# Hybrid encoder layer on eight cores: order of the second q tile, the steps' sums and the B tiles' SiLU

**Profiler page.** One profiled execution on the slowest core, in us unless ns is written; L12 is line 12 of the kernel. 1 busy time (PEld: TensorE's weight loads), 2 busy tenths in 40 slices (PEclk: granted clock), 3 DMA queues, 4 the chain that ended last, 5 costly groups with the idle time before them and its releaser, 6 DMA issues.

```text
span 620.3 us, 10209 instructions; the slowest of 8 cores (615.6 to 620.3 us)
## 1 busy us (share of the span) xinstructions
PE 578.4 (93%) x3968; PEld 539.9 (87%) x3968; DVE 457.3 (74%) x868; ACT 327.4 (53%) x587; POOL 104.0 (17%) x59
## 2 busy tenths in 40 slices
PE   2999989899998999999899989989999999999994
PEld 2888879799998999999797779979899999999993
DVE  2888958665858567495996777776977777777775
ACT  4856293536345363454738786666444444444444
POOL 1452224233140412314152100000000000000000
PEclk9999989999999999999999978989999999999999
DMA  8611312312123121212335107753566665555631
GB/s 232 222 34 35 102 37 71 111 35 52 41 57 103 58 47 46 58 37 66 126 111 167 40 1 221 208 150 102 172 197 178 198 190 181 178 192 180 200 105 69
DMA packets 26128, 71.53 MB, mean 115 GB/s; under 512 B 2480, under 2 KB 9952, under 8 KB 26080
## 3 DMA queue, kind: packets, MB, share of 16 engines
q1 hardware_dynamic: 22972, 68.75, 36.9%
q10 hardware_dynamic: 3108, 2.13, 1.2%
HBM read 69.79 MB, written 1.08 MB: 114 GB/s over the span
## 4 chain that ended last, share of the span: by engine, by line
PE 67%; DVE 15%; ACT 10%; issue 3%; POOL 2%; DMA 1%; SPq 0%; DVEq 0%; ACTq 0%; POOLq 0%
PE bank L524 15%; PE bank L526 15%; PE bank L525 15%; DVE working L1409 4%; PE bank L923 3%; PE bank L924 3%; PE bank L925 3%; PE bank L793 2%; PE bank L672 2%; DMA inputs<-x 1%; PE bank L696 1%; ACT normalised_rounded L968 1%; POOL weights_rounded L1837 1%; ACT weights_rounded L968 1%; DVE working L1356 1%
## 5 line engine op out<-in xcount | busy, mean ns | idle before, releaser
L524 PE MATMUL bank<-normalised_rounded,weights_rounded 128*128 128x344 f32 (+4 forms) x480 | 158.7, 331 | 17.4 <-DVE normalised_rounded L1349 13.6
L525 PE MATMUL bank<-normalised_rounded,weights_rounded 128*128 128x344 f32 (+4 forms) x480 | 153.7, 320 | 0.0
L526 PE MATMUL bank<-normalised_rounded,weights_rounded 128*128 128x344 f32 (+4 forms) x480 | 153.6, 320 | 0.0
L968 ACT CAST normalised_rounded<-normalised 128x1024 fp32r<-128x1024 f32 (+1 forms) x82 | 82.5, 1007 | 77.2 <-PE bank L526 51.1
L1341 DVE TENSOR_TENSOR normalised_rounded<-normalised,normalised_rounded 128x1024 fp32r<-128x1024 f32 (+1 forms) x82 | 95.8, 1169 | 22.7 <-ACT normalised_rounded L968 22.5
L524 PEld LDWEIGHTS bank<-normalised_rounded,weights_rounded 128*128 128x128 f32 x480 | 92.3, 192 | 22.2 <-issue 13.3
L1837 POOL TENSOR_TENSOR weights_rounded<-weights,weights_rounded 128x1024 fp32r<-128x1024 f32 x26 | 63.7, 2449 | 193.2 <-ACT weights_rounded L968 193.2
L524 PE MATMUL bank<-inputs_rounded,normalised_rounded 128*128 128x258 f32 (+1 forms) x336 | 95.2, 283 | 0.0
L525 PEld LDWEIGHTS bank<-normalised_rounded,weights_rounded 128*128 128x128 f32 x480 | 92.3, 192 | 3.1
L526 PE MATMUL bank<-inputs_rounded,normalised_rounded 128*128 128x258 f32 (+1 forms) x336 | 94.7, 282 | 0.0
L526 PEld LDWEIGHTS bank<-normalised_rounded,weights_rounded 128*128 128x128 f32 x480 | 92.1, 192 | 2.7
(11 more groups left out here) (247 smaller groups left out, 1027.2 us busy)
## 6 DMA issues: line engine op xcount, KB each, us to landing
normalised<-w_gu SPq DMA_DIRECT2D x44, 512.0 KB, 4.5
weights<-w_proj SPq DMA_DIRECT2D x32, 512.0 KB, 3.7
normalised<-w_down_rows SPq DMA_DIRECT2D x22, 512.0 KB, 4.2
normalised<-w_out_tiles SPq DMA_DIRECT2D x16, 384.0 KB, 4.7
inputs<-x SPq DMA_DIRECT2D x6, 688.0 KB, 13.6
working<-sums_by_head ACTq DMA_DIRECT2D x6, 346.7 KB
working<-bias SPq DMA_DIRECT2D x8, 192.0 KB, 3.5
working<-bias SPq DMA_DIRECT2D x8, 144.0 KB, 2.2
```

The source lines that it names most:

```text
L524: mm(out, hi_w, hi, start=first, stop=False)
L525: mm(out, hi_w, lo, start=False, stop=False)
L526: return mm(out, lo_w, hi, start=False, stop=last)
L968: copy(unit_hi(u), unit_raw(u)).then_inc(S["hi_split"], 1)
```

**Timings so far.**

- median of 3 runs: 623.32 us (621.81 to 623.65)
- profiled execution, its own time: 622.13 us
- its span, slowest core: 620.3 us
- spans of the eight cores: 615.6 to 620.3 us
- PE busy: 578.4 us (93%)
- DVE busy: 457.3 us (74%)
- ACT busy: 327.4 us (53%)
- POOL busy: 104.0 us (17%)
- chain that ended last, by engine: PE 67%, DVE 15%, ACT 10%

**Computes.**

```python
proj = h @ w_in                      # q, k, v, z, xBC and the raw steps dt
xbc = silu(depthwise_conv(xbc, conv_w, conv_b))      # width 5; x, B and C
dt = softplus(dt_raw + dt_bias)
da = dt * -exp(a_log)
a_cs = cumsum(da)                    # within a chunk, for each of two directions
decay = exp(where(lower, a_cs[l] - a_cs[s], -inf))
y_diag = (C B^T * decay) @ (x * dt)
states = B^T @ (exp(a_cs[-1] - a_cs) * x * dt)       # passed on from chunk to chunk
```

**Modification.** TensorE projects the second q tile ahead of the steps' sums, and the first C tile ahead of the sums' transpose. ScalarE applies SiLU to the second B tile directly behind the copies of the sums, and takes their exponentials and the logarithm behind the centre tap of the first C tile. The weights of the first C tile and of the first x tile are split sooner, and GpSimd makes the low half of the former. VectorE scales and convolves the first C tile ahead of its products with the exponentials and the subtraction that sets `qs_ready`.

```diff
--- before.py
+++ after.py
@@ -113,13 +113,13 @@
 
 def lo_on_vector(u):
     kind, i, _ = UNITS[u]
-    return kind == "down" or (kind, i) in (("conv", 1), ("conv", 2), ("conv", X0 + 4), ("z", 2), ("z", 4), ("z", 6)) or u >= U_BACK
+    return kind == "down" or (kind, i) in (("conv", 1), ("conv", X0 + 4), ("z", 2), ("z", 4), ("z", 6)) or u >= U_BACK
 
 
 
 JOBS = [("conv", t, p) for p in range(3) for t in range(2)]
-JOBS += [("k", 0, 0), ("k", 0, 1), ("q", 0, 0), ("k", 1, 0), ("k", 1, 1)] + [("bt", 0, p) for p in range(3)]
-JOBS += [("q", 1, 0), ("cst", 0, 0), ("conv", 2, 0)] + [("bt", 1, p) for p in range(3)] + [("conv", 3, 0)]
+JOBS += [("k", 0, 0), ("k", 0, 1), ("q", 0, 0), ("k", 1, 0), ("k", 1, 1), ("q", 1, 0)] + [("bt", 0, p) for p in range(3)]
+JOBS += [("conv", 2, 0), ("cst", 0, 0)] + [("bt", 1, p) for p in range(3)] + [("conv", 3, 0)]
 for _j in range(NX):
     JOBS += [("conv", X0 + _j, 0)] + ([("xw", _j - 1, 0)] if _j else []) + ([("yt", _j - 2, 0)] if _j > 1 else [])
     _vt = _j // 2 - (_j % 2 == 0) if _j % 2 else None
@@ -582,7 +582,7 @@
             project("q", 0, 0)
             for p in range(2):
                 project("k", 1, p)
-
+            project("q", 1, 0)
 
             pe.wait_ge(S["da_ready"], 1)
 
@@ -615,12 +615,11 @@
                     m.then_inc(S["job_done"], 1)
 
             turned_b(0)
-            project("q", 1, 0)
+            project("conv", 2, 0)
             n = JOB["cst", 0, 0]
             bank_free(n)
             pe.wait_ge(S["cs_copied"], 1)
             turn(turning(n)[0:96, 0:P], at(CSR, 96), ident).then_inc(S["job_done"], 1)
-            project("conv", 2, 0)
             turned_b(1)
             project("conv", 3, 0)
 
@@ -1087,19 +1086,21 @@
                     act.wait_ge(S["dt_abs"], 1)
                     activate(at(U_, N_DT), at(U_, N_DT), ACT.Exp, scale=-1.0).then_inc(S["dt_exp"], 1)
                 if job == ("k", 1, 0):
+                    split_to(UNIT["conv", 2] + 1)
                     silu(0)
+                if job == ("conv", 2, 0):
+                    split_to(UNIT["conv", X0] + 1)
                 if job == ("bt", 0, 2):
                     split_to(UNIT["conv", 3] + 1)
                     act.wait_ge(S["cs_done"], 1)
                     copy(at(CSR, 96), banks[5][:, 0:96]).then_inc(S["cs_copied"], 1)
                     copy(at(RK, 9)[0:GROUP], banks[5][0:GROUP, 480:489])
+                    silu(1)
+                if job == ("bt", 1, 2):
+                    centre(2)
                     activate(at(EX, 480), banks[5][:, 0:480], ACT.Exp).then_inc(S["cs_exp"], 1)
                     act.wait_ge(S["dt_floor"], 1)
                     activate(at(U_, 96), at(U_, 96), ACT.Ln).then_inc(S["dt_log"], 1)
-                    silu(1)
-                if job == ("bt", 1, 2):
-                    split_to(UNIT["conv", X0] + 1)
-                    centre(2)
                 if job == ("conv", 3, 0):
                     silu(2)
                     centre(3)
@@ -1465,7 +1466,8 @@
             conv(1, last=False)
             conv(1)
 
-            lo_of(UNIT["conv", 2])
+            scale(2)
+            conv(2)
             dve.wait_ge(S["cs_exp"], 1)
             for d in range(2):
                 m = tt(to_pairs(WWJ)[:, 3 * d:3 * d + 3], exps(192 + 48 * d, 48).rearrange("p (c j h) -> p c j h", c=NCH, j=NX),
@@ -1477,8 +1479,6 @@
             dve.wait_ge(S["dt_log"], 1)
 
             tt(to_pairs(QSJ), by_chunk(at(CSR, 96)), by_chunk(at(U_, 96)), ALU.subtract).then_inc(S["qs_ready"], 1)
-            scale(2)
-            conv(2)
             scale(3)
             conv(3)
             scale_keys(0)
```

**After the run.** The edit hardly moved the run time (+0.49%).

| | before | changed |
|---|---|---|
| median of all runs | 622.77 us (6) | 631.36 us (6) |
| runs that are compared | 620.9 to 623.65 us (6) | 625.62, 625.84, 626.37 us (3) |
| profiled execution, its own time / span | 622.13 / 620.3 us | 626.37 / 624.6 us |
| PE, DVE busy | 578.4, 457.3 us | 580.2, 459.5 us |

The ratio is 1.0049, with a 95% interval of 1.0027 to 1.007: slower by 0.49%, or 622.77 x 0.0049 = 3.1 us. The median of 631.36 us also holds three runs (636.34, 640.3 and 652.71 us) in which one die had a lower clock, and is not used.

The account below looks back on a forecast made before the run. The prediction took the late products on VectorE to hold the row load and the weight tile queued behind it, losing TensorE's 4.2 us lead: 623.3 + 4.4 = 627.7 us, range 623.5 to 630.5.

Parts of the forecast that it names:

- The queue: SyncE's loads: the next weight tile lands 12.9 us after the row load, near 108.4 instead of 103.96 us.
- The delay stays to the end: Behind VectorE's convolution of x and its SiLU everything shifts alike, so the 4.4 us delay stays.
- The lead: TensorE: second B tile's transposes near 86.2 instead of 89.54, first x projection 90.7 instead of 94.92; 4.2 us sooner.
- What makes the row load late: VectorE: convolution of C from 89.5 takes 3.77 us, products 2.2 more; ready at 95.4 instead of 87.1.
- The size: Whole kernel: 4.4 us slower, as the row load leaves 4.4 us later.
- The stall: TensorE, all three banks unread while ScalarE waits for the weight tile: a new stall of about 7 us.
- The other side: Weight tile lands as early as before; 3.55 us and some of 1.61 remain gained, about 619.5 us; faster 0.13.

**Why the prediction was right, and which of its steps missed.**

The changed kernel is slower by 0.49% (0.27 to 0.7%), about 3.1 us. The main cause: the logarithm of the steps' sums moved behind the first C tile's centre tap, the load that reads the sums back as rows (the row load) waits for it, and SyncE loads the second x tile's weights only behind that row load. Times marked as means are over the eight cores and count from VectorE's reciprocal of the steps. By the mean the sums were written to DRAM 0.6 us sooner than in the kernel before, yet the row load left 3.4 us later (34.1 instead of 30.6 us), as it stood 5.5 us behind that write instead of 1.5. With nothing changed but SyncE's order, the second x tile's weights loaded ahead of the sums' rows, the changed kernel went from 3.1 us slower to 2.7 us faster than the kernel before (ratio 0.9957). With the late exponentials and logarithm alone put into the kernel before, it became 6.1 us slower. The opposite, the changed kernel with the logarithm alone put back, was not run.

- **The queue.** The prediction said that the weight tile would follow the row load by the same 12.9 us, and land near 108.4. It was split at 108.07 on the slowest core, 12.4 us behind a row load at 95.67 (predicted 95.5). This step held. Between 96 and 102 us, with the row load in the queue, the transfers ran at 32 GB/s. In the next 6 us, with the weight tile under way too, they ran at 119 GB/s:

```profile
96.00:102.00 6.00, 6.00 (x40) 6.00 (x40) 4.10 (x6) 3.13 (x5) 2.39 (x1) 1.00 0.11 32
102.00:108.00 6.00, 4.70 (x33) 4.41 (x31) 1.91 (x4) 0.42 (x1) 0.00 (x0) 1.00 0.43 119
99.00:100.00 1.00, 1.00 (x8) 1.00 (x8) 1.00 (x1) 0.14 (x1) 1.00 (x1) 1.00 0.14 45
104.00:105.00 1.00, 1.00 (x9) 1.00 (x8) 0.00 (x0) 0.00 (x0) 0.00 (x0) 1.00 0.82 303
106.00:107.00 1.00, 0.70 (x5) 0.41 (x3) 0.00 (x0) 0.00 (x0) 0.00 (x0) 1.00 0.14 51
```

  This is the busy time of the engines in stretches of the changed kernel: TensorE, weight load, VectorE, ScalarE, GpSimd, then the granted clock, the busy share of the 16 DMA engines and GB/s. A share of 0.14 is 2.2 engines of 16. The packets of the same trace agree. The row load is 516 packets of 688 bytes, from 97.2 to 106.3 us, mostly two in flight at a time. The weight tile is 128 packets of 4096 bytes: 113 of them start between 102.7 and 105.1 us, with some 16 packets in flight, but the last 15 start only from 106.0 us, two at a time, and end at 107.6. ScalarE splits the tile at 108.07. So the tile seems to wait for its share on the two engines that the row load holds; which engine a packet ran on is not recorded, and no run changed the shape of the row load.
- **The delay stays to the end.** Right: the first x transpose was 3.0 us later and the kernel 3.1 us slower, and over the changed kernel and five further variants of the two kernels both moved together to within 0.7 us. Between the split of the second x tile's weights and the first x transpose lay 17.4 to 17.9 us by the mean in every kernel.
- **The lead.** The prediction had the second B tile's transposes at 86.2 us and the first x projection at 90.7. On the slowest core they began at 88.86 and 94.73, no lead to speak of. This step missed, because it priced VectorE's path as unchanged. GpSimd makes the first C tile's low half now and runs beside VectorE, and on half of the cores the second C tile's low half falls beside it too. Each such instruction costs VectorE about 2.1 us, so the B tiles' convolution ended at a mean of 25.5 us instead of 22.4. The Trainium skill says in "SBUF — State Buffer", section "Who interferes with whom", that a VectorE instruction with two inputs in SBUF contends with a GpSimd instruction that reads SBUF, and that the ports they share are an exclusive lock. The trace agrees: VectorE's twelve steps took 8.48 us with no GpSimd instruction beside them, 10.46 us with one and 12.59 us with two, each of 2.4 to 2.9 us. With GpSimd kept away the convolution took 8.47 us again, but the kernel was still 0.41% slower, as on six of the eight cores ScalarE's own reads and a split then came last. So this miss is at most a small part of what made the kernel slow. On the slowest core the clock took from the lead as well: TensorE stood still for 3.65 us before the transposes at 88.86, and its granted clock read 0.84 from 89 to 90 us and 0.50 (the 1.2 GHz level) from 90 to 93. In the kernel before, the slowest core's wait there was 2.41 us and the clock read 1.00 throughout.
- **What makes the row load late.** The prediction added the C tile's convolution (3.77 us from 89.5) and 2.2 us of products on VectorE. In the trace the convolution took 2.49 us, starting only at 91.83, and the last to arrive was ScalarE's logarithm, at 95.28, behind two table loads of 1.28 us. The sum of 95.4 came out right with two terms wrong, the start too early and the work too long: this agreement is luck. The prediction also let the row load of the kernel before hang on the products. They were done at 87.08 us; it was the sums' write at 89.54 that the load at 91.07 followed. The Trainium skill gives about 1283 ns for a table load in "ScalarE: Activation LUTs", section "What ACT_TABLE_LOAD costs", which the 1.28 us of the trace match; the drain of 1380 ns that it adds does not show here, as the exponential began 0.01 us after its table load.
- **The size.** Predicted 4.4 us, measured 3.1. The mis-sized term is the delay of the row load: 4.4 us was taken from one core, while the mean over the eight was 34.1 - 30.6 = 3.4 us. It went with the number of GpSimd instructions beside VectorE, one or two more than before: the row load left at 32.9 to 33.9 us on four cores and at 34.8 to 35.1 on the other four.
- **The stall.** About 7 us were predicted at the second product of B and C; it was 2.82 us on the slowest core and 2.5 to 4.5 us over the eight, and TensorE came to it at 106.69 us on the slowest core. Its length does not set the time: the first x transpose kept its 17.4 us from the split on every core of the changed kernel. But the clock fell behind it: on the slowest core it read 0.58 from 110 to 111 us, 0.50 from 111 to 113 and 0.71 from 113 to 114.
- **The other side.** The prediction's way to a faster kernel was a weight tile that does not hang on the row load, with 619.5 us. The run with that tile loaded first had a median of 620.75 us. The mechanism was real, and was not what this kernel does.

**What to carry to other kernels.**

When work moves behind other work, look past its first user: here the late logarithm had no cost that shows by itself (with the weight tile loaded first the kernel was 2.7 us faster although the row load left as late), but a DMA waited for it, and an unrelated weight load stood behind that DMA in the same engine's program order. Before giving an engine something with slack to do later, follow every wait of the in-order engines that use its result; here the cure was one place in the issuing order. And price moved work by what it does to its neighbours: a GpSimd low half of 2.4 us that looked free cost VectorE 2.1 us.

**What the runs showed of the hardware.**

- A row load of 347 KB, which spreads the sums over 86 partitions in rows of 688 bytes, ran at 41 to 45 GB/s while it was alone, with mostly two packets in flight and the 16 DMA engines at a busy share of 0.14, and took 9.1 us from its first packet to its last. The next DMA's issue then held SyncE for 6.1 to 6.7 us in the kernels with a weight load behind it, against 0.33 us for one at 84.46 us, where the DMA engines stood idle.
- A weight tile of 512 KB issued right behind the row load was split 11.5 to 13.1 us after the row load, its last 15 packets of 128 running two at a time at the very end; the median weight tile of a kernel landed 3.5 to 3.9 us after its issue.
- VectorE beside GpSimd: one fp32 low half of 2.4 us on GpSimd stretched VectorE's runs of steps with two inputs by 2.0 to 2.1 us (3.42, 5.50 and 7.62 us for seven steps with none, one and two beside them; 8.48, 10.46 and 12.59 us for twelve).
- TensorE's granted clock read 0.50 for some 3 us after the engine had stood still 3.65 us, and fell to 0.50 again behind the stall of 2.82 us on the same core. On the slowest core of the kernel before it stayed at 1.00 behind a wait of 2.41 us.
